# The first expert's rows gathered by one-hot columns as moving operand, copied by ScalarE

## The edit

The gather swaps its operands: for each of the 8 blocks of 128 model columns, the rows `xs` are the stationary operand (128x128) and the 96 one-hot columns of `m_P` the moving one, so that the product is already turned. Two blocks share a PSUM bank, and `pick_ps` counts pairs of blocks. ScalarE copies each block to `m_xt` with the gain as a scale for each partition; VectorE's turn and multiplication go. Partition p now holds column 128 k + p of the model and no longer 8 p + k, so the first expert's gate and up weights are loaded in that order of rows. TensorE waits for the first pair before the first product, and for each further pair before the block that uses it.

```diff
-            def weights(dst, s, e):
+            def weights(dst, s, e, first=False):
...
-                    src = moe_w_gu[0, bass.ds(e, 1), :, c0:c0 + 4 * WIDE[c]].rearrange("o (p k) c -> p (o k) c", k=KD)
+                    rows = "o (k p) c -> p (o k) c" if first else "o (p k) c -> p (o k) c"
+                    src = moe_w_gu[0, bass.ds(e, 1), :, c0:c0 + 4 * WIDE[c]].rearrange(rows, k=KD)
...
-                weights(ring_part(n), s, e).then_inc(part_full[n % RAWS], 16)
+                weights(ring_part(n), s, e, p == 0).then_inc(part_full[n % RAWS], 16)
...
             squared(3, 1, 12)
+            for j in range(KD // 2):
+                act.wait_ge(pick_ps, j + 1)
+                for k in (2 * j, 2 * j + 1):
+                    last = act.activation(m_xt[:, 0, 0:GROUPS[0], k, :],
+                                          bank[:, PICK_BANK[j], CAPS[0] * (k % 2):CAPS[0] * (k % 2) + CAPS[0]]
+                                          .rearrange("p (g t) -> p g t", t=32),
+                                          ACT.Copy, scale=gain[:, G_FFN1 + k:G_FFN1 + k + 1])
+                last.then_inc(rows_ready, 1)
             act.wait_ge(lg_shift, 1)
...
-            for g in range(GROUPS[0]):
-                dve.wait_ge(pick_ps, g + 1)
-                step(dve.transpose(m_xt[:, 0, g, :, :], bank[:, 7 - g, 0:256].rearrange("p (a b) -> p b a", b=KD)))
-                dve.tensor_tensor(m_xt[:, 0, g, :, :], m_xt[:, 0, g, :, :],
-                                  gain[:, G_ROWS:G_ROWS + KD].unsqueeze(2).broadcast_to([P, KD, 32]),
-                                  ALU.mult).then_inc(rows_ready, 1)
...
-            for g in range(GROUPS[0]):
+            for k in range(KD):
                 for tb in range(TB):
-                    for q in range(4):
-                        last = mm(bank[32 * q:32 * q + 32, 7 - g, 0:256], m_P[:, tb, 32 * g:32 * g + 32],
-                                  xs[:, tb, 256 * q:256 * q + 256], start=tb == 0, stop=tb == 1)
-                last.then_inc(pick_ps, 1)
+                    last = mm(bank[:, PICK_BANK[k // 2], CAPS[0] * (k % 2):CAPS[0] * (k % 2) + CAPS[0]],
+                              xs[:, tb, P * k:P * k + P], m_P[:, tb, :], start=tb == 0, stop=tb == 1)
+                if k % 2:
+                    last.then_inc(pick_ps, 1)
...
-                        if p == 0 and ph == 0 and k == 0:
-                            pe.wait_ge(rows_ready, g + 1)
+                        if p == 0 and ph == 0 and g == 0 and k % 2 == 0:
+                            pe.wait_ge(rows_ready, k // 2 + 1)
```

More of the change, by code:

```diff
@@ L72 @@
 DOWN_BANK = (6, 7, 2, 3)
+PICK_BANK = (7, 6, 4, 3)
 GROUPS = (3, 2, 3, 3, 3, 3, 4, 2)
@@ L1149, in _ @@
                     if p == LAST and c == 0:
-                        act.wait_ge(pick_ps, 4)
+                        act.wait_ge(pick_ps, 5)
                         act.activation(m_PT.rearrange("p g t -> p (g t)"), bank[:, bank_of(LAST, "P turned", 0), :], ACT.Copy).then_inc(PT_ready, 1)
@@ L1156, in _ @@
             with act.If(most > 0):
-                act.wait_ge(pick_ps, 6)
+                act.wait_ge(pick_ps, 7)
                 with act.Fori(0, SPILLS) as i:
@@ L1823, in _ @@
             for tb in range(TB):
-                dve.wait_ge(pick_ps, tb + 5)
+                dve.wait_ge(pick_ps, tb + 6)
                 for half in range(2):
```

## The program it belongs to

```python
def moe_swiglu(xn, w_router, w_gu, w_down):
    logits = (xn @ w_router).astype(jnp.float32)
    vals, idx = lax.top_k(logits, TOP_K)              # TOP_K = 2
    wts = jax.nn.softmax(vals, axis=-1)
    combine = jnp.sum(jax.nn.one_hot(idx, N_EXPERTS, dtype=jnp.float32) * wts[..., None], axis=-2).astype(xn.dtype)
    out = jnp.zeros_like(xn)
    for e in range(N_EXPERTS):                        # N_EXPERTS = 8
        out = out + combine[..., e:e + 1] * swiglu(xn, w_gu[e], w_down[e])
    return out
```

## Baseline

| What | Value |
|---|---|
| time, median of 3 runs | 1435.15 us (1432.82 to 1435.51) |
| span of the profiled execution | 1434.9 us |
| TensorE busy | 1377.5 us (96%) |
| VectorE busy | 439.3 us (31%) |
| ScalarE busy | 292.0 us (20%) |
| weight queue, share of 16 DMA engines | 77.2% |
| chain that ended last | PE 66%, SyncE's queue 18%, DMA 8%, VectorE 5% |
| a ScalarE copy of 128x256 from PSUM (L1141) | 385 ns |

### Profiler output for the unedited kernel

How to read it: one execution, slowest core, us unless ns; L and a number is a source line. 1 busy time by engine, 2 the same in 40 slices (tenths; PEclk the granted TensorE clock), 3 DMA queues, 4 the chain that set the end, 5 groups by cost and what they waited for, 6 DMA issues and landing times.

```text
span 1434.9 us, 30836 instructions
## 1 busy us (share of the span) xinstructions
PE 1377.5 (96%) x13855; PEld 836.5 (58%) x13855; DVE 439.3 (31%) x673; ACT 292.0 (20%) x540; POOL 74.0 (5%) x124
## 2 busy tenths in 40 slices
PE   7999999999999898999979999999999999999996
PEld 6888778888777654679633254354354344335553
DVE  1389755554775845110100110110110210101030
ACT  4644444443642531000000000000000000000000
POOL 2000100000012001001001001001001001000100
PEclk9999999999999999999999999999999999999999
DMA  9423495546620906999999999999999999998997
GB/s 363 162 87 116 131 312 176 176 147 190 172 85 14 390 1 257 408 419 394 401 419 400 420 419 401 420 419 400 421 419 395 421 420 406 420 403 327 360 418 292
DMA packets 113124, 444.88 MB, mean 310 GB/s; under 512 B 11117, under 2 KB 37782, under 8 KB 82266
## 3 DMA queue, kind: packets, MB, share of 16 engines
q1 hardware_dynamic: 106160, 431.92, 77.2%
q0 software_dynamic: 3872, 10.52, 2.0%
q10 hardware_dynamic: 2954, 0.40, 0.2%
HBM read 433.88 MB, written 8.92 MB: 309 GB/s over the span
## 4 chain that ended last, share of the span: by engine, by line
PE 66%; SPq 18%; DMA 8%; DVE 5%; issue 2%; POOL 1%; ACT 1%; DVEq 0%; ACTq 0%
PE bank L2418 23%; PE bank L2425 11%; SPq L623 9%; PE bank L2025 9%; SPq L627 8%; PE bank L2042 4%; PE bank L1895 4%; DMA ring<-in_moe_w_down 4%; DMA ring<-in_moe_w_gu 3%; PE bank L1936 3%; PE bank L2288 2%; PE bank L1917 2%; PE bank L2111 2%; PE bank L1969 1%; PE bank L2182 1%
## 5 line engine op out<-in xcount | busy, mean ns | idle before, releaser
L2418 PE MATMUL bank<-ring,xT 128*32 128x384 f32 (+1 forms) x5248 | 503.4, 538 | 7.1 <-DMA ring<-in_moe_w_gu 6.3
L2418 PEld LDWEIGHTS bank<-ring,xT 128*32 128x32 f32 x5248 | 206.3, 110 | 294.3 <-issue 233.3
L2425 PE MATMUL bank<-ring,arena 128*32 128x256 f32 x4544 | 253.5, 379 | 12.1 <-DMA ring<-in_moe_w_down 12.1
L1797 DVE TENSOR_TENSOR arena<-arena,bank 128x384 f32<-128x384 f32 (+1 forms) x46 | 27.3, 594 | 724.7 <-PE bank L2418 724.7
L2425 PEld LDWEIGHTS bank<-ring,arena 128*32 128x32 f32 x4544 | 158.8, 110 | 106.6 <-DMA ring<-in_moe_w_down 23.3
L1310 DVE TENSOR_TENSOR ring_lo<-ring,f_whi 128x1024 fp32r<-128x1024 f32 x66 | 80.7, 1226 | 74.4 <-ACT f_whi L921 74.4
L1135 ACT ACTIVATE arena<-bank 128x384 f32<-128x384 f32 (+1 forms) x46 | 25.0, 544 | 378.9 <-PE bank L2418 378.9
L1141 ACT ACTIVATE arena<-bank 128x256 f32<-128x256 f32 x22 | 8.5, 385 | 445.1 <-PE bank L2425 444.5
L921 ACT ACTIVATE f_whi<-ring 128x1024 fp32r<-128x1024 f32 x66 | 69.8, 1062 | 78.4 <-PE bank L2025 48.1
L2418 PE MATMUL bank<-arena,xT 128*32 128x512 f32 (+1 forms) x640 | 66.3, 547 | 0.0
L1895 PE MATMUL bank<-xT,ring 128*128 128x256 f32 x256 | 56.2, 383 | 0.0
(11 more groups left out here) (320 smaller groups left out, 1285.7 us busy)
## 6 DMA issues: line engine op xcount, KB each, us to landing
ring<-in_moe_w_gu SPq DMA_DIRECT2D x112, 1024.0 KB, 24.1
ring<-in_moe_w_down SPq DMA_DIRECT2D x98, 1024.0 KB, 26.8
ring<-in_moe_w_gu SPq DMA_DIRECT2D x116, 768.0 KB, 24.5
ring<-in_ffn_w_gu SPq DMA_DIRECT2D x22, 1024.0 KB, 7.9
ring<-in_hgrn_w_in SPq DMA_DIRECT2D x16, 1024.0 KB, 15.0
arena<-in_moe_w_gu SPq DMA_DIRECT2D x16, 1024.0 KB, 22.8
arena<-in_moe_w_down SPq DMA_DIRECT2D x14, 1024.0 KB, 27.1
ring<-in_ffn_w_down SPq DMA_DIRECT2D x10, 1024.0 KB, 6.3
```

The costliest lines, as they stand in the source:

```text
L2418: last = mm(bank[32 * j:32 * j + 32, b, 0:WIDE[c]], m_xt[:, x, g, k, :], w[:, WIDE[c] * j:WIDE[c] * j + WIDE[c]], start=k == 0, stop=k == ...
L2425: last = mm(bank[32 * j:32 * j + 32, y, 0:256], m_t[c][:, g, b, :], w[:, b % 2, 256 * j:256 * j + 256], start=c == 0 and b == 0, stop=c == ...
```

## Timing with the edit

About level: a run takes 0.17% more time than it did.

| | kernel before | changed kernel |
|---|---|---|
| median of 10 runs | 1434.24 us (1432.79 to 1435.51) | 1436.47 us (1435.26 to 1440.37) |
| ratio, 95% interval | | 1.0017 [1.0009, 1.0025] |
| profiled execution, span | 1434.9 us | 1435.6 us |

The changed kernel is slower by 2.4 us, with an interval of 1.3 to 3.6 us (the ratio times 1434.2 us). The prediction had it 1.1 us faster by its sum. It gave most of its chance to a change within 0.2%, and 0.17% is one, but the direction was wrong and 1436.47 us lies above its range.

A forecast was written before the change was run, and what follows sets the result against it. TensorE's own chain from the gather bounds, with DMA mattering too; 1.0 to 1.5 us saved, 0.5 to 0.7 possibly given back, a 0.43 us wait gone: about 1.1 us saved. Forecast 1433.8 us, range 1431.6 to 1435.9.

The forecast's parts named there:

- its sum: Gather saving, less half-pace first products, plus the removed VectorE wait: about 1.1 us saved.
- the count of weight loads: New gather: 16 matmuls at up to 250 ns, priced from the router's 125 ns, take 3.5 to 4.0 us, saving 1.0 to 1.5.
- The prediction's reading that the gather runs at 1.2 GHz: Before the experts: granted clock 0.57 over 556 to 562 us, so nearly the whole gather runs at 1.2 GHz.
- Its counter-case: Load-heavy gather keeps 1.2 GHz some 6 us more, first products lose 3 us: 1437.5 us; slower by over 0.2% got 0.08.
- The order of the weight rows: First expert's loads: same transfer rate expected; as a danger, a few per cent slower, 1437.5 us; slower by over 0.2% got 0.08.
- ScalarE keeps pace: After the gather: ScalarE's eight copies of 96 columns should keep pace, since its copies of 256 columns take 385 ns.
- The wait of 0.43 us for VectorE: First expert's products: the third group's wait of 0.43 us for VectorE goes.
- The earlier scatter: Routing scatter starts perhaps 4 us earlier, partly in DMA's slack, worth up to another 1 us.
- That a shift at the gather reaches the end: An earlier start of the first expert's products moves the weight ring's refill and the end by the same amount.

## Review

### Why the prediction was wrong

**The main cause.** The new gather is longer, not shorter, and TensorE does nothing else meanwhile. It needs 32 matmul instructions, each with its own load of a 128x128 stationary block. In the two first traces, where the granted clock around the gather was nearly the same (0.57 and 0.56), it took 6.04 us where the old one took 5.02 us: 1.0 us more. With half of the new gather left out and all else of the change kept, the loss was gone (ratio 0.9999); with the new gather made twice, the ratio rose from 1.0017 to 1.0037. The measured loss was 2.4 us, interval 1.3 to 3.6, so the 1.0 us at a like clock are not all of it; a part that the clock may have is told below, and the rest is open. From the gather's start to the first expert's first down product the changed kernel took 78.33 us. A second trace of the kernel before took 76.41 us, but its clock rose earlier; the first took 78.5 us, with a stop of TensorE of 0.59 us that no other trace has and with products of 73.5 us in place of 72.16. Neither difference is the loss by itself.

**The step that failed: the count of weight loads.** The prediction took the router's matmuls, whose stationary block has the same shape, at 125 ns, allowed up to 250 ns at 1.2 GHz, and multiplied by the 16 products of the new gather: 3.5 to 4.0 us. The 125 ns were those of an instruction, and a float32 product is two instructions in these traces. With 32 the prediction's own price gives 7 to 8 us at 1.2 GHz, 2 to 3 us more than the old gather and not 1.0 to 1.5 us less. The trace of the kernel before could have told it. The router has 16 products (8 blocks times 2 halves of the tokens), and its line in that trace, by instructions (count, then shortest, median and longest in ns, first and last start us), is this:

```profile
L2278 PEld LDWEIGHTS bank<-arena x32: 190/192/192, 548.5 to 552.9; 128*128 128x128 f32 x32
L2278 PE MATMUL bank<-arena x32: 173/256/256, 549.0 to 552.9; 128*128 128x8 f32 x32
```

32 instructions for 16 products. The changed gather shows the same, at a clock that was mostly half:

```profile
L2414 PEld LDWEIGHTS bank<-arena,xs x32: 192/333/337, 556.5 to 562.2; 128*128 128x128 f32 x32
L2414 PE MATMUL bank<-arena,xs x32: 274/421/500, 556.5 to 562.3; 128*128 128x96 f32 x32
```

ScalarE's copies date the pairs of blocks, 8 instructions each: they come 1.70 us apart at half clock (558.55 and 560.25 us) and 0.89 us apart at the end (561.70 and 562.59 us). That is 213 and 111 ns for an instruction, the latter close to the router's (24 in 2.59 us, 108 ns). The router has 8 moving columns and the gather 96, so the number of moving columns hardly set this time. By these prices 32 instructions are worth 3.6 us at 2.4 GHz and 6.8 us at 1.2 GHz, an estimate; the 6.04 us were at both. The old form has 24 products in 48 instructions:

```profile
L2411 PE MATMUL bank<-xs,arena x48: 380/634/634, 556.5 to 561.2; 128*32 128x256 f32 x48
556.94 0.23 PEld L2411 LDWEIGHTS bank<-xs,arena 128*32 128x32 f32 x4 [0.20 <-issue]
557.37 0.22 PEld L2411 LDWEIGHTS bank<-xs,arena 128*32 128x32 f32 x4 [0.20 <-issue]
...
1161.74 36.26 PE bank L2425 x672
```

One of them lasts 380 to 634 ns, but they go in fours on 32 columns each, side by side, and at half clock a four starts every 0.43 us (556.94 and 557.37 us): 107 ns for an instruction. At full clock the down products of the same shape took 36.26 us for 672 (L2425), 54 ns each. That makes 5.1 us for 48 at half clock and 2.6 us at full clock. The swap therefore costs about 1.0 us at full clock (3.6 less 2.6) and 1.7 us at half clock (6.8 less 5.1), by estimate.

The Trainium skill, "TensorE: Matmul & The Clock Gate", section "LDWEIGHTS (loading the stationary operand)", says that a load takes time by its columns and not by its rows, about P / 1.2 ns for P columns; for 128 columns that is 107 ns. The step of 111 ns from one instruction to the next at the end of the gather is close to it; at half clock the step was 213 ns, twice as long. "FP8 and Floating Point Precision", section "TensorE Precision Notes", in the Trainium skill, says that true float32 takes four passes through the array; the traces show two instructions for one product, which fits with two passes in each, but the passes themselves are not in the records.

**The clock.** The prediction's reading that the gather runs at 1.2 GHz held for the execution that it read. Its counter-case was that the load-heavy gather would keep the clock low for longer. This did not happen in the changed kernel's trace: 0.56 over 556 to 562 us, for 0.57. But it did in others. In four traces the gather began about a microsecond earlier, at 555.3 to 555.7 us, with the clock at 0.50 from 553 us on. With the old gather (in the kernel before, and with the weight order alone changed) the clock rose before 559 us and the gather took 4.25 us. With half of the new gather it was 0.50 over 556 to 559 us and 0.58 over 559 to 562; with the new gather on the old weight order (columns in steps of 8) it stayed at 0.50 up to 565 us, and that gather took 7.91 us. The changed kernel itself was not traced in such an execution. The runs fit with it: of 54 listed runs of the kernel before, 8 had a mean granted clock of 0.996 or more, and these took 1430.2 to 1434.3 us; of the 10 of the changed kernel and the 34 of the test kernels with its gather or a variant of it, none had more than 0.995. The mean, listed to three digits for each run, was 0.9934 over the 10 runs of the changed kernel and 0.9941 over 29 runs of the kernel before. The difference of 0.0007 over 1435 us is 2 us more at half clock, or up to 1 us of lost work. So a part of the loss may come from a clock that rises later; how large a part, the runs do not tell.

**The order of the weight rows,** named in the prediction as another danger, is not the cause. The old gather with the new order had a ratio of 1.0007 with an interval from 0.9996 to 1.0017 and the same 76.4 us for the stretch from the gather to the first down product; the new gather with the old order stayed slow at 1.0038.

**ScalarE keeps pace,** as predicted: its copies waited for the gather each time and took 0.57 us for a pair. A copy of 96 columns took 337 ns in the median.

**The wait of 0.43 us for VectorE,** before the third group of the first products, was a term of the sum that was worth nothing. It is a wait of TensorE's weight loads, and both traces of the kernel before have it:

```profile
562.02 0.13 PEld L2418 LDWEIGHTS bank<-ring,xT 128*32 128x32 f32 x4 [0.19 <-issue]
562.59 0.21 PEld L2418 LDWEIGHTS bank<-ring,xT 128*32 128x32 f32 x8 [0.43 <-DVE xT L1712]
562.99 0.13 PEld L2418 LDWEIGHTS bank<-ring,xT 128*32 128x32 f32 x4 [0.19 <-issue]
...
560.79 0.21 PEld L2418 LDWEIGHTS bank<-ring,xT 128*32 128x32 f32 x8 [0.43 <-DVE xT L1712]
```

The first three lines are of the first trace, the last is of the second. The usual step is four loads in 0.32 us; from 562.02 to 562.99 us there are 12 loads in 0.97 us, so nothing was lost. In the second trace the products took 72.16 us with this wait, and the changed kernel's took 72.30 us without it.

**The earlier scatter** happened and filled DMA's slack: 347 for 289 GB/s from 562 to 580 us and 419 for 398 GB/s from 580 to 600 us, some 1.5 MB of lead. From 640 to 660 us the DMA engines then moved 344 GB/s, 56 less than before, which is 1.1 MB of the lead given back while TensorE was busy without a gap: loads ahead of TensorE have to wait for it to use up the ring. With the scatter held back the ratio was 1.0024 for 1.0017, and in the one trace of each the last store came 1.9 us later after the gather's start (872.94 for 871.08 us). So the term of up to 1 us in the prediction is neither shown nor excluded; it did not pay for the gather.

**That a shift at the gather reaches the end** was right in the prediction, only with the other sign. The ring's refill came 1.1 us later in the changed kernel (566.62 for 565.49 us in the first trace of the kernel before). With the gather made twice, the first down product came 3.56 us later in relation to the gather's start, and the ratios differ by 2.9 us.

### What to carry to other kernels

Before operands are swapped, count TensorE's instructions in the trace and not the products in the source: here each float32 product was two instructions with a load each, so a few moving columns behind a load of a full 128x128 block cost 111 to 213 ns, twice. A form that looks awkward, four 32-column products side by side with 256 moving columns each, was faster than the tidy one. And where the effect is some tenths of a per cent, one trace of each kernel isn't enough: the first trace of the kernel before was of a long execution, and compared with it the slower kernel looked level; the second was of a short one, and compared with it the loss in this stretch looked twice what a like clock shows (1.92 for 1.0 us). The times of many runs, with the gather halved and doubled, decided.

### What the runs showed of the hardware that was not expected

The granted clock at the same place of the same program differs between executions: it was 0.65 from 559 to 562 us in one trace of the kernel before and 1.00 in the other, and the old gather took 5.02 and 4.25 us. With the new gather and an equally early start, the clock rose later than with the old one: it was 0.50 over 556 to 559 us with half of it, for 0.58 with the old one. Stationary columns taken with a step of 8 made the step from one instruction of the gather to the next 239 ns at half clock (copies 1.91 us apart for 8), where contiguous ones took 213 ns (1.70 us).
